# A hybrid decoder block on eight Trainium2 cores: the first half walked backwards, part of its sums kept in PSUM, and banks, temporaries and copy engines chosen by the list scheduler

## The chip, the cores and the metric

One Trainium2 chip, all eight NeuronCores, each running the same program on its own data. Core 2b+h takes half h (2048 tokens) of sequence b; there are four sequences of 4096 tokens. No core talks to another. The metric is the device time of the slowest core, in microseconds (us).

## The reference, cut to what matters

Model width is 1024, one layer, chunked gated linear attention (GLA) with 4 heads beside a short convolution, then a squared-ReLU MLP.

```python
h = modulate(rmsnorm(x, norm1_w), shift1, scale1)      # shift/scale from silu(c) @ w_ada
q, k, v, g, lr, cb, cc, cx, ga, gb = split(h @ w_in)
log_a = log_sigmoid(lr @ w_gate_up + b_gate) / 16      # per token and key channel
o = gla_chunked(q*dk**-0.5, k, v, log_a)               # S_t = diag(a_t) S_{t-1} + k_t^T v_t ; o_t = q_t S_t
y_a = (rmsnorm(o, gla_norm_w) * silu(g)) @ w_proj_a
y_b = (cb * causal_conv3(cc * cx)) @ w_proj_b
x = x + gate1 * ((sigmoid(ga)*y_a + sigmoid(gb)*y_b) @ w_out)
h2 = modulate(rmsnorm(x, norm2_w), shift2, scale2)
x = x + gate2 * (square(relu(h2 @ w_mlp1)) @ w_mlp2)
return rmsnorm(x, final_norm_w)
```

The GLA state S at the middle of the sequence is a decayed sum over all earlier tokens. A core of the second half needs it, and every core works it out from the first half of its sequence (a core of the first half multiplies the result by a flag of zero).

## The kernel before, in words

Tokens are worked on in chunks of 512. `x_prev` holds the first half of the sequence (chunks i = 0 to 3), `x_cur` the core's own half (chunks i = 4 to 7, called t = 0 to 3 there). Weights come as 1024x512 tiles, cast to bf16 by the transfer, through a ring of five buffers `wsl` on the GpSimd (POOL) DMA queue, in the order of `plan()`; activations come on the SyncE (SP) queue into `xb`.

*Front.* Four `w_ada` tiles give the shift and scale of the first norm. Until the last of them has landed no normalised chunk can be finished: chunk 0 keeps its transposes in four PSUM banks (`hold`), and scale and shift are applied when they are known.

*First half* (the loop over `i in range(4)`). For a chunk: `sq`/`xscale` normalise `xb` into `xn`; eight `tr_piece` transpose it on TensorE and evacuate with scale and shift into `hT`; `lr_piece` multiplies by the low-rank gate weights and splits the result into bf16 parts; `gate_pieces` multiplies by the gate weights, takes Exp and Ln on ScalarE, and sums along the chunk with a scan on VectorE (`Vscan`) into `Bt`. The decay to the chunk's end needs the scan's last column `nb`, so `e2 = exp(Bt/16 + nb)` follows, one ScalarE operation per head. `kprev` multiplies keys by `e2` into `kdT`; four `ktr` transpose these into `ke`; eight `m_piece` (4 heads x 2 halves of 512 columns) form `ke`^T `xn`. Each lands in a PSUM bank of its own and VectorE adds it to the running sum in SBUF, which decays by `dP`:

```python
Vstt(Mf.t[:, h, n * 512:(n + 1) * 512], Mf.t[:, h, n * 512:(n + 1) * 512], dP[:, h:h + 1], p_[:, :],
     ALU.mult, ALU.add, mk + pk + ["dP"], mk)
```

At the end `m_cast` casts `Mf` to bf16 on POOL, and `s0_pieces` turns it into the state.

*Second half*: `dense(t)` (q, k, v, gates of a chunk) woven with `gla_pieces(t-1)` (scores, state updates, outputs). Here `dense` uses three PSUM banks (`DB`, 5 to 7), the GLA phases the other five, each phase with its own.

*Rest*: convolution (`conv_piece`), silu gate, the merge, the output projection, and the MLP: per quarter of the hidden width `w1_stage` (relu on ScalarE, square on VectorE) and `w2_stage` (per 128 tokens two matmul groups, each evacuated by `add_x1`: one VectorE multiply out of PSUM and one add). In the last quarter `final_norm` takes the sum of squares and scales each 128 tokens, which are then stored; `w2_stage(3, 2)` stands between `w1_stage(3, 3)` and `w2_stage(3, 3)`.

*Order.* All operations are recorded with the buffers that they read and write. `Prog.finish` is a list scheduler: each engine looks at the first `WINDOW` of its operations that are left (24 on TensorE, 32 on ScalarE and VectorE), takes the one that can start first by planned costs (within `SLACK`, the oldest), and the order so found is written out per engine with semaphore waits. Banks (`bank`) and the six temporaries of 128x512 f32 (`tmp`) are dealt out in turn while recording, before anything is ordered. Helpers record the operations, so most lines of the profile are those of a helper: L314 is ScalarE's, L321, L324, L327, L336, L339 and L342 are VectorE's, L349 a matmul, L359 a transpose, L386 a weight transfer. Tiles tell the steps apart.

## Time and profile before

| what | value |
|---|---|
| median of three runs shown | 1330.69 us (lowest 1329.75) |
| the profiled execution, its own time | 1331.18 us |
| span of its slowest core (core 7) | 1329.6 us |
| spans of the eight cores | 1325.5 to 1329.6 us |
| busy: TensorE (PE), VectorE (DVE), ScalarE (ACT) | 1251.2, 756.8, 452.2 us |

All times below are from the start of core 7's span. What lies outside the span is 1.6 us.

### The profile page before, as it was taken

The numbers are of one execution on the slowest core, as the hardware profiler recorded it, in microseconds if no ns is written. First come the engines' busy times: TensorE is split into PE (matmuls) and PEld (weight loads), VectorE is DVE, ScalarE is ACT, GpSimd is POOL, SyncE is SP. The second block draws the span as 40 slices with busy tenths as digits, with TensorE's granted clock in tenths as the row PEclk, the third lists the DMA queues.
The fourth block names the chain that finished last, engine by engine and source line by source line (L and its number), as shares of the span: only waits on it lengthen the run. The fifth ranks groups of instructions, "written<-read, shape, count | busy, mean of one in ns | idle before, by whom it ended". The sixth has DMA issues, their size and how long they took to land.

```text
span 1329.6 us, 19215 instructions; the slowest of 8 cores (1325.5 to 1329.6 us)
## 1 busy us (share of the span) xinstructions
PE 1251.2 (94%) x6764; PEld 608.4 (46%) x6764; DVE 756.8 (57%) x1220; ACT 452.2 (34%) x950; POOL 95.3 (7%) x134
## 2 busy tenths in 40 slices
PE   0678999999999999999999999999999999999996
PEld 0334565555554444444444444544444444444442
DVE  2467835766675555433322325777666556665678
ACT  1476825766442222331111112543111221112333
POOL 2000101233320000000000000000000000000000
PEclk9789999999999999999999999999999999999999
DMA  9465511001634545322111238004303033031113
GB/s 177 115 189 171 155 49 64 1 1 33 111 57 75 92 79 104 64 44 52 32 32 33 47 66 267 1 1 80 64 1 64 0 64 64 1 64 32 65 64 127
DMA packets 18173, 93.18 MB, mean 70 GB/s; under 512 B 2352, under 2 KB 2448, under 8 KB 12192
## 3 DMA queue, kind: packets, MB, share of 16 engines
q0 software_dynamic: 7632, 52.46, 22.2%
q1 hardware_dynamic: 10448, 39.50, 8.6%
q8 instruction: 55, 0.90, 0.3%
q14 instruction: 38, 0.31, 0.1%
HBM read 135.93 MB, written 8.39 MB: 109 GB/s over the span
## 4 chain that ended last, share of the span: by engine, by line
PE 88%; DVE 3%; ACT 3%; DMA 3%; issue 2%; POOL 0%; DVEq 0%; ACTq 0%; POOLq 0%
PE psf L349 86%; DMA wsl<-w_ada 3%; PE psf L359 2%; ACT Bt L314 1%; DVE Bt L342 1%; ACT hT L314 1%; DVE tmp L321 1%; ACT tmp L314 0%; DVE Mf L336 0%; DVE x L336 0%; ACT v L314 0%; DVE tmp L339 0%; ACT on L314 0%; DVE xn L327 0%; DVE kdT L336 0%
## 5 line engine op out<-in xcount | busy, mean ns | idle before, releaser
L349 PE MATMUL psf<-hT,wsl 128*128 128x512 bf16 x2944 | 659.5, 380 | 8.1 <-ACT hT L314 2.7
L349 PEld LDWEIGHTS psf<-hT,wsl 128*128 128x128 bf16 x2944 | 286.2, 98 | 350.7 <-issue 15.3
L314 ACT ACTIVATE tmp<-psf 128x512 f32<-128x512 f32 (+1 forms) x272 | 158.8, 584 | 588.6 <-PE psf L349 588.2
L349 PE MATMUL psf<-wsl,aT 128*128 128x512 bf16 x1024 | 223.3, 379 | 0.0
L349 PEld LDWEIGHTS psf<-wsl,aT 128*128 128x128 bf16 x1024 | 100.2, 98 | 120.5
L321 DVE TENSOR_TENSOR aT<-tmp 128x512 bf16<-128x512 f32 x128 | 88.6, 692 | 115.3 <-ACT tmp L314 113.6
L321 DVE TENSOR_TENSOR tmp<-tmp,psf 128x512 f32<-128x512 f32 (+1 forms) x72 | 45.2, 628 | 152.2 <-ACT tmp L314 152.2
L321 DVE TENSOR_TENSOR x<-x,tmp 128x512 f32<-128x512 f32 x160 | 110.6, 692 | 16.9 <-DVE tmp L321 2.9
L321 DVE TENSOR_TENSOR tmp<-psf,g2b 128x512 f32<-128x512 f32 x128 | 88.3, 690 | 27.4 <-PE psf L349 27.4
L336 DVE SCALAR_TENSOR_TENSOR tmp<-ub,cst,tmp 128x512 f32<-128x512 f32 x64 | 48.1, 751 | 32.3 <-ACT tmp L314 29.1
L330 POOL TENSOR_SCALAR S_bf<-S,dec 128x256 bf16<-128x256 f32 x60 | 55.1, 935 | 142.6 <-DVE S L336 75.9
L349 PE MATMUL psf<-wsl,hT 128*128 128x512 bf16 x256 | 60.1, 379 | 2.0 <-ACT v L314 1.2
L359 PE MATMUL psf<-ident,xn 128*128 128x128 bf16 x352 | 28.3, 230 | 35.3 <-DVE xn L327 33.7
L349 PE MATMUL psf<-cbuT,wsl 128*128 128x512 bf16 x256 | 60.5, 379 | 0.0
L349 PE MATMUL psf<-ogT,wsl 128*128 128x512 bf16 x256 | 60.5, 379 | 0.0
L349 PE MATMUL psf<-wsl,zT 128*128 128x512 bf16 x256 | 55.9, 379 | 0.0
L386 POOL DMA_DIRECT2D wsl<-w x16 | 8.4, 528 | 480.4 <-PE psf L349 480.4
L359 PEld LDWEIGHTS psf<-ident,xn 128*128 128x128 bf16 x352 | 23.7, 103 | 41.4 <-issue 37.9
L336 DVE SCALAR_TENSOR_TENSOR ogT<-ogT,cst,tmp 128x512 bf16<-128x512 bf16 x32 | 24.0, 752 | 31.5 <-ACT tmp L314 31.5
L321 DVE TENSOR_TENSOR ub<-tmp,psf 128x512 f32<-128x512 f32 x32 | 22.0, 687 | 33.5 <-PE psf L349 30.6
L314 ACT ACTIVATE hT<-psf,modT,a1T 128x512 bf16<-128x512 bf16 x40 | 30.0, 780 | 26.5 <-DVE a1T L321 13.1
L349 PEld LDWEIGHTS psf<-ogT,wsl 128*128 128x128 bf16 x256 | 25.1, 98 | 30.2
(156 smaller groups left out, 1050.5 us busy)
## 6 DMA issues: line engine op xcount, KB each, us to landing
wsl<-w POOLq DMA_DIRECT2D x16, 1024.0 KB, 9.7
wsl<-w_ada POOLq DMA_DIRECT2D x12, 1024.0 KB, 12.0
xb<-x_prev SPq DMA_DIRECT2D x16, 512.0 KB, 7.0
xb<-x_cur SPq DMA_DIRECT2D x16, 512.0 KB, 5.6
wsl<-w_merge POOLq DMA_DIRECT2D x8, 1024.0 KB, 9.0
x<-x_cur SPq DMA_DIRECT2D x16, 512.0 KB, 10.6
out<-x SPq DMA_DIRECT2D x15, 512.0 KB, 2.7
wsl<-w_conv POOLq DMA_DIRECT2D x8, 768.0 KB, 12.9
```

The source lines that it names most:

```text
L314: P.op("act", lambda e: e.activation(out=out, in_=in_, func=func, **kw), r, w, cost=0.19 + 0.00083 * size(in_) + (0.2 if "accum_out" in kw ...
L321: V(lambda e: e.tensor_tensor(out=out, in0=a, in1=b, op=op), out, r, w)
L330: P.op("pool", lambda e: e.tensor_scalar_mul(out=out, in0=a, scalar1=s), r, w, cost=0.27 + 0.0026 * size(out))
L336: V(lambda e: e.scalar_tensor_tensor(out=out, in0=a, scalar=s, in1=b, op0=op0, op1=op1, **kw), out, r, w)
L342: V(lambda e: e.tensor_tensor_scan(out=out, data0=d0, data1=d1, initial=0.0, op0=ALU.mult, op1=ALU.add), out, r, w, each=0.0022)
L349: ins = e.matmul(out=o, lhsT=l, rhs=rh, start=st, stop=sp_)
L359: ins = e.transpose(out=o, in_=i, identity=idn[:, :])
L386: P.op("pool", lambda e: e.dma_start(out=dst, in_=src), list(after), [("w", j % NW)], dma=f"w{j % NW}", cost=6.5)
```

## The change

Six things, each quoted from the diff below without its indentation (nearly all of the program body moved into a function `record(P, place)`, which is called twice).

1. `x_prev` is handed over with its tokens in reverse order. The decay from a token to the end of the half is then a running sum from the first token seen, so the scan carries on from chunk to chunk (`Bx`, one column wider, starting at the last value of the chunk before), `e2` depends on no later token, and earlier sums never have to be rescaled. `nb`, `dP` and the update of `ks` per chunk go; `weights(i)` computes `e2` for two heads by one operation.
2. The sums of the left 512 columns of `Mf` stay in four PSUM banks through all four chunks (accumulating matmuls). The right 512 columns are copied out at chunk 0 and added by VectorE afterwards. Chunk 3 writes bf16 `Mb` at once; `m_cast` goes.
3. The order of the first half: from chunk 1 on, transposes, low-rank product, normalising of the chunk after next and gates of the next chunk are recorded ahead of the chunk's `kprev`. For the first two chunks `rstd` is taken per 128 tokens.
4. `bank`, `tmp` and the pairs `tmp2` are placed by the list scheduler: an operation that touches one first takes the free one that was released earliest; unless it is the oldest left on its engine, one must stay free. The pools of fixed banks go.
5. Evacuations written with `AV` can go to ScalarE or VectorE; the scheduler takes VectorE where ScalarE would start more than `MARGIN` later.
6. `x_prev`'s first four loads go to the POOL queue. At the end `w1_stage(3, 3)` is woven with `w2_stage(3, 2)`, and the last 128 tokens are finished in halves (`last_subtile`), the store of one half on the ScalarE queue. `lr_piece` needs one cast less.

```diff
+    def schedule(self, sizes):
...
+        def fit(i, oldest):
+            t, got = 0.0, []
+            for k in first[i]:
...
+                if len(av) <= (0 if oldest else sizes[kind][1]):
+                    return None, None
+                b = min(av, key=lambda b: max(fr[b:b + w]))
...
+                    if len(engs) > 1:
+                        other = engs[1 - engs.index(e)]
+                        if max(free[other], ready[i]) < st + (MARGIN if e == engs[1] else 0.0):
+                            continue
...
-        for i in order:
-            self.emit(*self.ops[i][:5])
...
-        Mf = B("Mf", [4, 1024], F32, oD + 12 * KB)
+        Bx = B("Bx", [4, 514], F32, oD + 12 * KB)
+        Mf = B("Mf", [4, 512], F32, oD + 20 * KB + 256)
...
+        def AV(out, in_, r, w, scale=None, bias=None):
...
+            P.op(("act", "dve"), (lambda e: e.activation(out=out, in_=in_, func=func, **kw), av), r, w,
+                 cost=(0.19 + 0.00083 * size(in_), 0.13 + 0.0008 * size(in_)))
...
-        def bank(pool=(0, 1, 2, 3, 4, 5, 6, 7)):
-            i = rr.get(pool, 0)
...
+        def bank():
+            b, k = where("ps")
+            return psf[b], k or [("bank", b)], psb[b]
...
-        xload(0)
+        xload(0, eng="pool")
...
+            if i < 2:
+                A(lnv[:, s:s + 1], ss[:, s:s + 1], AF.Ln, [("ss", s)], [("lnv", s)], scale=1.0 / D, bias=EPS)
+                A(rstd[:, s:s + 1], lnv[:, s:s + 1], AF.Exp, [("lnv", s)], [("rstd", s)], scale=-0.5)
...
-                if kc % 2 and (i > 4 or kc % 4 == 3):
-                    Vts(hT.t[:, sl, kc, :], pb[:, 0:512], a1T[:, kc:kc + 1], modT[:, kc:kc + 1], ALU.mult, ALU.add,
-                        rd, hk(sl, kc))
...
+                AV(hT.t[:, sl, kc, :], pb[:, 0:512], rd, hk(sl, kc), scale=a1T[:, kc:kc + 1], bias=modT[:, kc:kc + 1])
...
-                        Vscan(Bt.t[:, g_, :], done1[:, 0:1].to_broadcast([128, 512]), Bt.t[:, g_, :], gk + ["done1"], gk)
-                        Vts(nb[:, g_:g_ + 1], Bt.t[:, g_, 511:512], -1.0 / 16.0, None, ALU.mult, ALU.bypass, gk, [("nb", g_)])
+                        Vscan(Bx.t[:, g_, 1:513], done1[:, 0:1].to_broadcast([128, 512]), Bt.t[:, g_, :],
+                              gk + ["done1"] + Bx.k((g_ * 514, 1)), Bx.k((g_ * 514 + 1, 512)), initial=Bx.t[:, g_, 0:1])
...
+        def weights(i):
+            for h in (0, 2):
+                e2, e2k = tmp2()
+                A(e2[:, :, :], Bx.t[:, h:h + 2, 0:512], AF.Exp, Bx.k((h * 514, 1028)), e2k, scale=-1.0 / 16.0)
...
-                MM([(p_[:, :], ke[0].t[:, h, s * 128:(s + 1) * 128], xn.t[:, s, n * 512:(n + 1) * 512], s == 0, s == 3)
-                    for s in range(4)], ke[0].k((h * 512, 512)) + xn.k(), pk)
...
+                if n == 0:
+                    if i == 0:
+                        mbank[h] = bank()
+                    p_, pk, _ = mbank[h]
+                else:
+                    p_, pk, _ = bank()
+                MM([(p_[:, :], ke[0].t[:, h, s * 128:(s + 1) * 128], xn.t[:, s, n * 512:(n + 1) * 512],
+                     s == 0 and (n == 1 or i == 0), s == 3 and (n == 1 or i == 3)) for s in range(4)],
+                   ke[0].k((h * 512, 512)) + xn.k() + (pk if n == 0 and i else []), pk)
...
+                elif i == 0:
+                    AV(Mf.t[:, h, :], p_[:, :], pk, mk)
+                elif i < 3:
+                    Vtt(Mf.t[:, h, :], Mf.t[:, h, :], p_[:, :], ALU.add, mk + pk, mk)
+                else:
+                    Vtt(Mb.t[:, h, 512:1024], Mf.t[:, h, :], p_[:, :], ALU.add, mk + pk, bk)
...
-            for h in range(4):
-                run([kprev(i, h)] + ([tr[2 * h], tr[2 * h + 1]] if i else []))
...
+            if i:
+                run(tr + [lr_piece(i + 1)] + norm + gs[0:2] + ks_[0:2] + gs[2:4] + ks_[2:4])
+            else:
+                run(ks_)
...
+                run(ms[0:2] + tr + [lr_piece(i + 1)] + norm + gs)
...
+            if i < 3:
+                weights(i + 1)
+            run(ms)
...
+        def last_subtile(a_):
+            s, c = 15, 3
+            for n, parts in ((0, ((0, 512),)), (1, ((0, 256), (256, 256)))):
...
-        for i in range(4, 16):
-            w1_stage(i // 4, i % 4)
-            w2_stage((i - 1) // 4, (i - 1) % 4)
-        w2_stage(3, 3)
+        for i in range(4, 15):
+            run(w1_stage(i // 4, i % 4))
+            run(w2_stage((i - 1) // 4, (i - 1) % 4))
+        weave(w1_stage(3, 3), w2_stage(3, 2))
+        run(w2_stage(3, 3))
...
+        planned = Prog()
+        record(planned, None)
+        order, place = planned.schedule({"ps": (8, 1), "tmp": (NTMP, 1)})
+        P = Prog()
+        record(P, place)
+        P.emit_all(order)
...
-        m["x_prev"] = np.ascontiguousarray(x[b, 0:TOK].reshape(16, 128, D))
+        m["x_prev"] = np.ascontiguousarray(x[b, 0:TOK][::-1].reshape(16, 128, D))
```

## Rows read from the trace of the kernel before

**Rows 1.** The page's span in 40 equal slices (33.2 us each), busy tenths

```profile
PE   0678999999999999999999999999999999999996
```

**Rows 2.** Chain that ended last, in order of time: start, us, what

```profile
834.93 1.79 PE psf L359 x32
...
918.05 391.97 PE psf L349 x1816
```

**Rows 3.** Busy time by stretches: PE, PEld, DVE, ACT, POOL, PE clock, DMA share, GB/s

```profile
44.30:159.50 115.20, 93.31 (x516) 44.99 (x517) 81.74 (x157) 82.13 (x145) 4.57 (x7) 0.90 0.55 159
101.00:159.50 58.50, 51.10 (x306) 25.38 (x305) 48.47 (x93) 43.46 (x78) 3.48 (x5) 1.00 0.60 176
160.00:400.00 240.00, 231.84 (x1539) 133.21 (x1538) 152.97 (x284) 128.53 (x346) 61.45 (x68) 1.00 0.21 46
400.00:1318.00 918.00, 918.00 (x4548) 423.06 (x4546) 501.19 (x738) 228.69 (x437) 19.53 (x37) 1.00 0.28 59
```

**Rows 4.** Timeline of the front, PE: start, us, instructions, idle before and its releaser

```profile
39.24 0.97 PE L349 MATMUL psf<-cact_bf,wsl 128*128 128x1 bf16 x32 [1.06 <-DMA wsl<-w_ada]
...
44.30 3.57 PE L349 MATMUL psf<-hT,wlr 128*128 128x512 bf16 x8 [4.09 <-ACT hT L314]
```

**Rows 5.** Busy time by stretches of 10 us, the last before `w_ada` landed

```profile
30.00:40.00 10.00, 6.75 (x158) 6.72 (x159) 3.30 (x9) 0.00 (x0) 0.00 (x0) 0.98 1.01 172
```

**Rows 6.** Timeline of the first half, PE alone

```profile
61.06 0.58 PE L359 MATMUL psf<-ident,kdT 128*128 128x128 bf16 x4 [4.36 <-DVE kdT L336]
...
75.45 1.89 PE L349 MATMUL psf<-hT,wlr 128*128 128x512 bf16 x8
...
83.65 1.02 PE L349 MATMUL psf<-tmp,wg 128*128 128x512 bf16 x4 [1.31 <-DVE tmp L321]
...
159.55 3.62 PE L349 MATMUL psf<-hT,wsl 128*128 128x512 bf16 x16
```

**Rows 7.** Busy time by stretches of 2 us, PE alone, one of each slow stretch

```profile
46.00:48.00 2.00, 2.00 (x6) 0.50 1.01 367
...
68.00:70.00 2.00, 2.00 (x13) 0.50 0.98 377
...
98.00:100.00 2.00, 2.00 (x12) 0.50 0.67 139
```

**Rows 8.** Groups by shape, 44 to 152 us: count, busy us, mean ns, idle before

```profile
L314 ACT ACTIVATE hT<-psf,modT,a1T 128x512 bf16<-128x512 bf16 x25 | 18.7, 781 | 7.4 <-PE psf L359 7.4
L336 DVE SCALAR_TENSOR_TENSOR Mf<-Mf,dP,psf 128x512 f32<-128x512 f32 x24 | 17.1, 743 | 7.5 <-PE psf L349 6.7 <-ACT dP L314 0.8
...
L314 ACT ACTIVATE tmp<-Bt,nb 128x512 f32<-128x512 f32 x16 | 10.9, 721 | 0.4 <-DVE nb L324 0.2
...
L314 ACT ACTIVATE Bt<-Bt 128x1024 f32<-128x1024 f32 x8 | 8.5, 1061 | 0.5 <-ACT Bt L314 0.4
...
L324 DVE TENSOR_SCALAR hT<-psf,a1T,modT 128x512 bf16<-128x512 bf16 x8 | 4.2, 540 | 1.1 <-PE psf L359 1.1
```

**Rows 9.** Timeline of the last MLP stages, PE alone

```profile
1277.03 13.98 PE L349 MATMUL psf<-hT,wsl 128*128 128x512 bf16 x64
1290.85 27.79 PE L349 MATMUL psf<-wsl,aT 128*128 128x512 bf16 x128
```

**Rows 10.** Timeline of the last MLP stages, ACT alone

```profile
1291.11 0.60 ACT L314 ACTIVATE tmp<-psf 128x512 f32<-128x512 f32 x1 [1.13 <-PE psf L349]
```

**Rows 11.** Timeline of the last MLP stages, DVE alone, to its end

```profile
1291.81 0.69 DVE L321 TENSOR_TENSOR aT<-tmp 128x512 bf16<-128x512 f32 x1 [1.03 <-ACT tmp L314]
...
1319.38 1.28 DVE L336 SCALAR_TENSOR_TENSOR x<-x,rstd,fnw 128x1024 f32<-128x1024 f32 x1
...
1322.76 0.69 DVE L321 TENSOR_TENSOR x<-x,tmp 128x512 f32<-128x512 f32 x1
1323.36 1.28 DVE L336 SCALAR_TENSOR_TENSOR x<-x,rstd,fnw 128x1024 f32<-128x1024 f32 x1
1325.38 1.41 DVE L336 SCALAR_TENSOR_TENSOR x<-x,rstd,fnw 128x512 f32<-128x512 f32 x2 [0.74 <-ACT rstd L314]
```

More of the change, by code:

```diff
@@ L53, in finish @@
         last_w, readers, sem_last = {}, {}, {}
+        users, first = {}, [[] for _ in range(n)]
+        touch = [[] for _ in range(n)]
         for i, (eng, fn, reads, writes, dma, cost) in enumerate(self.ops):
@@ new lines, in piece, with run @@
+                def piece(h):
+                    def run():
+                        f(h)
+                        if h == 3 and not prev:
+                            last()
+                    return run
+                return [(0.25, piece(h)) for h in range(4)]
+            def weights(i):
+                for h in (0, 2):
+                    e2, e2k = tmp2()
+                    A(e2[:, :, :], Bx.t[:, h:h + 2, 0:512], AF.Exp, Bx.k((h * 514, 1028)), e2k, scale=-1.0 / 16.0)
+                    e2p[h] = (e2[:, 0, :], e2k)
+                    e2p[h + 1] = (e2[:, 1, :], e2k)
@@ new lines, in run @@
+            def run(ps):
+                for _, f in ps:
+                    f()
+            for s in range(4):
+                sq(0, s)
+                xscale(0, s)
+            for g in range(8):
+                Vcopy(wlr[:, :, g * 16:(g + 1) * 16], wlrs.t[:, :, :], wlrs.k(), ["wlr"])
+            part = [wgp[1][0][:, :].bitcast(BF16)[0:16, j * 512:(j + 1) * 512] for j in range(2)] + [
+                wgp[2][0][:, :].bitcast(BF16)[0:16, 0:512]]
+            pk_ = [wgp[1][1], wgp[1][1], wgp[2][1]]
@@ new lines, in record, with cw_ap @@
+            for j in range(3):
+                Vtt(ks[:, :], ksp[:, 0:4] if j == 0 else ks[:, :], ksp[:, j * 4 + 4:j * 4 + 8], ALU.add,
+                    [("ksp", 0), ("ksp", j + 1), "ks"], ["ks"])
+            d0 = dense(0)
+            run(d0[0:12])
+            weave(d0[12:], s0_pieces())
+            for t in range(1, 4):
+                weave(gla_pieces(t - 1), dense(t))
+            done_w(4)
+            def cw_ap(m, j):
+                c = C_CW + m * 3 + j
+                return cst[:, c:c + 1]
@@ new lines, in record @@
+            for s in range(8):
+                o_sub(s)
+                if s == 5:
+                    tr2(0)
+            run(w1_stage(0, 0))
+            tr2(1)
+            for s in range(8, 12):
+                o_sub(s)
+            run(w1_stage(0, 1))
+            tr2(2)
+            for s in range(12, 16):
+                o_sub(s)
+            done_w(2)
+            run(w1_stage(0, 2))
+            tr2(3)
+            P.op("sp", lambda e: e.dma_start(out=fnw.t[:, :], in_=fnwb_d), [], fnw.k(), dma="c4")
@@ new lines, in record @@
+            run(w2_stage(0, 0))
+            run(w1_stage(0, 3))
+            run(w2_stage(0, 1))
+            run(w2_stage(0, 2))
+            for i in range(4, 15):
[3 more added lines that the diff above has]
+            run(w2_stage(3, 3))
+            done_w(2)
+            flush()
+            assert wi[0] == len(plan_), wi
+            P.op("sp", None, [("out", s) for s in range(15)] + [("out", 15, n) for n in range(2)], [])
```

1558 lines of the change are left out of this document (778 added, 780 removed).

## The prediction

> **What bounds the kernel now.** I read the 40 slices first. PE stands at nine tenths in all but the first four and the last [rows 1]: what the change can give back lies at the ends. The table of busy time by stretches makes that exact [rows 3]. From 400 to 1318 us PE is busy in all of 918 us, and the chain of waits has one PE piece of 392 us there [rows 2]; that stretch, 69% of the span, can only lose. So the account has four other parts:
>
> - Front, 0 to 44.3 us. PE's first dense work waits for `hT`, which waits for the fourth `w_ada` tile; that landed at 39.2 [rows 4], with the DMA engines at share 1.01 in the ten us before [rows 5].
> - First half, 44.3 to 159.5 us (115.2 us). The low-rank product of chunk 0 begins it [rows 4], the first second-half projection ends it [rows 6].
> - Second half, 160 to 400 us: PE idle 240 - 231.8 = 8.2 us [rows 3].
> - Tail: the last MLP stages begin at 1290.85 and hold 128 matmuls [rows 9]; at 1.7275 us for 8 (64 take 1290.85 - 1277.03 = 13.82) PE ends at 1318.5. The span ends at 1329.6, so the tail is 11.1 us.
>
> How much of the first half is PE's own work? Groups of 8 matmuls of 512 columns: 5 of `lr_piece`, 2.5 of gates (20 single ones), 16 of `kprev`, 16 of `m_piece` (32 x 4 matmuls): 39.5 x 1.7275 = 68.2 us. Transposes: 192 at 1.79/32 us [rows 2] = 10.8. The eight f32 transposes of `special_front` are taken as 1.2, 2.7 times the bf16 price. Together 80.2 us at the full clock. So 35 us of 115.2 are lost: 21.9 idle (115.2 - 93.3 busy [rows 3]) and 13 in which PE counts as busy but gives less, most of it in three stretches at half the clock (about 44 to 50, 60 to 70 and 95 to 101 us; one row of each in rows 7). Where 8 dense matmuls take 1.73 us at 2.4 GHz, two us at 1.2 GHz hold 6 matmuls [rows 7]. Each slow stretch follows a gap of PE: 4.09 us before 44.3 [rows 4], 4.36 us before 61.06 [rows 6].
>
> Where the gaps come from: chunk 0's keys wait for its gates (gates, Exp, Ln, scan, `nb`, `e2`, `kdT`; the transposes of `kdT` come at 61.06), and chunk 1's low-rank product runs only at 75.45 and its gates at 83.65 [rows 6], so the same wait returns before chunk 1's keys. From 101 us on PE is busy 51.1 of 58.5 us at the full clock [rows 3]: 13% lost.
>
> **The change part by part.** The profiled execution took 1331.2 us (span 1329.6 and 1.6 outside); the sum is made on that, and the median, 1330.7, lies 0.5 below.
>
> *Front.* x of chunk 0 moves from SP's queue to the head of POOL's, so `sq`, `xscale` and the held transposes come earlier. The same bytes must pass before the fourth `w_ada` tile, with the engines full. Four more issues on POOL lie ahead of the weights, but beside x's own transfer. I take 0; bounds -2 (x no longer shares) to +2 us (issue delays that show).
>
> *DVE and ACT in the first half.* They are busy 81.7 and 82.1 us there [rows 3]. Removed: 32 accumulating operations on `Mf` at 0.743 [rows 8] = 23.8 us, replaced by 12 adds at 0.69 (an add of two f32 tiles of 512 columns [rows 11]) and 8 copies at 0.54 to 0.78 (the two prices of an evacuation of 512 columns [rows 8]): 8.3 + 5.3 = 13.6, so 10 less. `e2`: 16 x 0.721 becomes 8 x 1.061 (a 1024-column Ln as the nearest row [rows 8]): 3 less. `nb`, `dP`, a cast per chunk go; six extra pairs of Ln and Exp for `rstd` and three one-column copies come: about even. Total 163.9 - 13 = 151, or 75 each if `AV` evens them out. That is below PE's 80.2: PE becomes the bound if nothing waits. Every copy that goes to DVE is also cheaper, 0.540 against 0.781 [rows 8]. Where this stays on the engines that do not end last it is worth nothing by itself; what it gives is that PE's waits shorten.
>
> *Start of the first half.* The entry is as before: PE idle until about 44.3, half clock until about 50, cost 2.9 us (5.7 us of busy time at half speed). The split's chain is one cast shorter. `e2` for two heads must now wait for two scans, so the first `kdT` comes about a microsecond before or after 60. What changes is what PE has meanwhile: with `rstd` per 128 tokens the second x chunk can be normalised as its tiles land (they do so beside `w_k`, before 50 us if the DMA engines keep the 367 GB/s of 46 to 48 us [rows 7]), so transposes and low-rank product of chunk 1 fit into 56 to 63 us, and its gates come near 68 instead of 83.65 [rows 6]. PE then has chunk 0's `m_piece` (6.9 us) and its own transposes (0.9) until chunk 1's `e2`, some 8 us after its gates. I count 5 us of waiting in place of the 4.4 at 61 and what follows; bounds 1 to 12 (the old pattern with its half clock).
>
> *Steady part.* Work left after that is about 54.6 of the 80.2 us. I keep the loss at the rate of before, 13% [rows 3]: 54.6/0.874 - 54.6 = 7.9 us. For less: lighter DVE and ACT, gates one chunk ahead. For more: four of eight banks are held by the sums, and one of the rest must stay free for all but the oldest operation. Bounds 2 and 22.
>
> First half: 80.2 + 2.9 + 5 + 7.9 = 96.0 against 115.2: gain 19.2 us. x of later chunks stays on SP's queue, and each load waits only for `xscale` of its tile, as now; the POOL casts that go lie beside PE's work.
>
> *Second half.* 8.2 us idle. Three banks for `dense` become a share of eight, `Mb` needs no cast. I take a third, 2.5 us; bounds -4 (an order that suits GLA less) and +6.
>
> *Middle.* Nothing can be gained; the same scheduler with other placing can lose. I take 0; bound: rival 3.
>
> *Tail.* Two opposite terms. Weaving ends with the last `w1` group, and `w2_stage(3, 3)` needs its square at once: now relu starts 0.26 after the end of the matmul group and takes 0.60 [rows 9, 10], the square follows at 1291.81 and takes 0.69 [rows 11]: 1.65 us that `w2_stage(3, 2)` hides today and nothing hides then. Against it, DVE's period in `w2_stage` of the last quarter is 1323.36 - 1319.38 = 3.98 us per 128 tokens [rows 11] (four operations of 0.6 to 0.7 and the norm) where PE needs 3.455: eight in a row put DVE well behind PE (last add ends at 1322.76 + 0.69, 4.9 after PE), four put it some 3 behind (0.5 for each, and the norms that wait ahead of the last adds). The last sum of squares takes 512 columns instead of 1024 (0.60 against 1.06 in ScalarE's rows [rows 8, 10]), and one scaling of 512 instead of two in a row before the last store (0.7 [rows 11]). I count 4.9 - 3.0 + 0.4 + 0.7 = 3.0 gained, 1.65 lost: 1.3; bounds -1.5 and +3.5.
>
> Sum: 19.2 + 2.5 + 1.3 = 23.0; 1331.2 - 23.0 = 1308.2, and 0.5 less for the median: 1308.
>
> **The rivals.**
>
> *Rival 1, more is given back.* If chunk 1's gates come early enough, PE never idles long enough after 50 us to lose the clock again, and the steady loss falls to a few per cent: start 1.5, steady 3, first half 80.2 + 2.9 + 4.5 = 87.6, gain 27.6; second half 4; tail 1. 1331.2 - 32.6 - 0.5 = 1298. For it: PE's work of 80.2 us exceeds DVE's and ACT's 75, and from 101 us on the clock already holds at 1.00 [rows 3]. Against it: before, the same scheduler with all eight banks lost 13%.
>
> *Rival 2, banks or evacuations become the bound.* Four banks serve 25 uses per chunk (12 transposes, 4 gates, 9 groups). A use lasts fill, wait for a queue, evacuation and release: with 1.5 us of waiting about 4.2 us for a group (1.73 + 1.5 + 0.7 + 0.3) and 2.6 for a small one (0.2 instead of 1.73), 80 us over 4 banks, 20 per chunk; with 2.5 us of waiting 26. Then the first half takes about 4 x 25 + 8 = 108, gain 7; with 3 elsewhere 1321. For it: DVE and ACT stay busy about three quarters of the time, each a queue in order. Against it: the left sums need no bank of their own.
>
> *Rival 3, slower.* With four banks PE stops often, the clock stays at 1.2 GHz through much of the first half. Rows show the price: 6 matmuls in 2 us [rows 7]. At a share f of PE's work at half clock and 16 us of gaps the first half takes 80.2 (1 + f) + 16; it equals today's 115.2 at f = 0.24, and with f = 0.6 it is 144, 29 us more; less 3.8 given back elsewhere, 1356. For it: gaps of 4.1 and 4.4 us were each followed by a slow stretch [rows 4, 6, 7]. Against it: from 101 to 159 us gaps of 7.4 us in all left the clock at 1.00 [rows 3]. The Trainium skill, "TensorE: Matmul & The Clock Gate", section "A second HAM failure mode: psum-queue depth-cycling", says that a kernel that cycles through PSUM banks lets PE pause so often between matmul groups that its clock swings between half and full. By that rule the four banks would bring this rival; by the row of 101 to 159 us, where groups alternated with waits on eight banks, they do not, and no run here yet shows four.
>
> *Rival 4, it doesn't do what it says*: the scheduler works from planned costs, and a misplaced operation (an `AV` on an engine that is late, planned alike for 0.78 and 0.59) costs back the gain. This is rival 2's time by another road, and is counted there.
>
> **How the numbers follow.** Forecast 0.46; rival 1 0.25; rivals 2 and 4 0.21; rival 3 0.04; 0.04 for a loss of some 10 us in the middle or second half. The range leaves out 2 in 10: from 1298, rival 1's own, to 1322, past rival 2. Two per cent, about what a measurement here tells from no change, is 1304 below and 1357 above. Faster by more: rival 1 and an eighth of the forecast, 0.31. Slower by more: 0.03, most of rival 3. Same: 0.66.
>
> **What would show it.** The first query projection at about 140 us; chunk 1's gates before 72; one slow stretch of the clock, not three; DVE and ACT about 75 us each before that; PE full from about 375 us on; PE stopped once, 1.6 us, before the last `w2` stage, and a tail of about 8 us. Wrong would be: waits of PE for evacuations throughout the first half (rival 2), 0.50 in most 2-us rows there (rival 3), gaps after 400 us, or a fourth `w_ada` tile that lands at another time than 39 us.

## The result, and the profile after

The changed kernel takes 1321.02 us (median; lowest 1319.16) against 1330.69. The ratio is 0.9929, 95% interval 0.9912 to 0.9946: 0.7% faster, about 10 us where 23 were forecast. (In this case some executions ran with a lower clock on one die; all ratios, and the medians given with the experiments, leave them out, and where few others are left the profiled execution alone is used.)

The busy time of the changed kernel by stretches, core 5, the slowest; columns as in [rows 3]:

```profile
44.30:156.30 112.00, 93.06 (x516) 45.90 (x517) 78.73 (x137) 75.32 (x130) 2.14 (x4) 0.92 0.57 163
101.00:156.30 55.30, 47.01 (x276) 23.58 (x274) 41.75 (x74) 35.16 (x58) 1.05 (x2) 0.97 0.65 186
160.00:400.00 240.00, 238.76 (x1598) 138.17 (x1598) 151.89 (x283) 128.00 (x345) 60.98 (x68) 1.00 0.23 51
400.00:1290.00 890.00, 889.56 (x4401) 409.81 (x4399) 486.63 (x716) 215.85 (x409) 18.46 (x35) 1.00 0.27 58
```

Against [rows 3], VectorE and ScalarE are lighter in the first half, nearly as forecast (78.7 and 75.3 us busy for 81.7 and 82.1), but PE is idle 18.9 of 112.0 us there, and from 101 us on it loses 15% where it lost 13. The second half went from 8.2 us idle to 1.2. The PE timeline, against [rows 6] and [rows 9] (start, us, instructions, idle before and its releaser; L429 is a matmul, L439 a transpose, L374 a ScalarE operation, L415 an `AV` on ScalarE, and in the kernels below these numbers shift by up to two):

```profile
61.77 0.58 PE L439 MATMUL psf<-ident,kdT 128*128 128x128 bf16 x4 [5.37 <-DVE kdT L396]
...
73.94 1.89 PE L429 MATMUL psf<-hT,wlr 128*128 128x512 bf16 x8
...
80.44 0.38 PE L429 MATMUL psf<-tmp,wg 128*128 128x512 bf16 x1
...
87.09 5.15 PE L429 MATMUL psf<-hT,wsl 128*128 128x512 bf16 x16 [1.23 <-ACT hT L415]
...
104.96 0.61 PE L439 MATMUL psf<-ident,xn 128*128 128x128 bf16 x8
108.68 0.61 PE L439 MATMUL psf<-ident,xn 128*128 128x128 bf16 x8 [3.12 <-ACT hT L415]
...
156.37 3.62 PE L429 MATMUL psf<-hT,wsl 128*128 128x512 bf16 x16
...
1294.56 15.68 PE L429 MATMUL psf<-wsl,aT 128*128 128x512 bf16 x72 [1.97 <-DVE aT L381]
```

Chunk 1's gates begin at 80.4, not before 72; the first query projection at 156.4, not 140. The gap ahead of the first `kdT` transposes is a microsecond longer than before, and a new one stands at 105.6 to 108.7. What PE waited for there is seen on ScalarE:

```profile
102.19 1.06 ACT L374 ACTIVATE Bt<-Bt 128x1024 f32<-128x1024 f32 x1
105.43 1.06 ACT L374 ACTIVATE hT<-xb 128x1024 bf16<-128x1024 f32 x1 [2.18 <-DMA xb<-x_cur]
106.39 0.19 ACT L374 ACTIVATION_READ_ACCUMULATOR hT<-xb 128x1 f32 x1
106.72 1.06 ACT L374 ACTIVATE hT<-xb 128x1024 bf16<-128x1024 f32 x1
107.69 0.19 ACT L374 ACTIVATION_READ_ACCUMULATOR hT<-xb 128x1 f32 x1
107.78 0.76 ACT L415 ACTIVATE hT<-psf,modT,a1T 128x512 bf16<-128x512 bf16 x1
```

ScalarE, which works in order, stands before the square of x(4)'s first tile until that has landed; the evacuation (L415) for which PE waits is queued behind two squares. The clock is at half speed after each of these gaps, and from about 88 us on behind a run of short stops before evacuations (0.2 to 1.2 us, the last one in the row at 87.09, where 16 matmuls take 5.15 us instead of 3.62). 2-us stretches of PE (busy, clock, DMA share, GB/s; compare [rows 7]):

```profile
64.00:66.00 2.00, 1.81 (x6) 0.50 0.23 70
...
88.00:90.00 2.00, 2.00 (x6) 0.50 1.01 414
112.00:114.00 2.00, 2.00 (x6) 0.50 1.04 385
1296.00:1298.00 2.00, 2.00 (x6) 0.50 0.65 262
```

The cores no longer agree. The view of the cores has spans of 1312.9 to 1319.5 us; cores 0, 3, 5 and 6 have a gap of 2.0 to 3.2 us near 108, the other four one of 0.8:

```profile
core 4: 1312.9 us, clock 0.983
core 5: 1319.5 us, clock 0.991
```

So the kernels below are compared by sections of PE's timeline, each the median of the eight cores of the profiled execution (us): first half, from chunk 0's low-rank product to the first f32 query product (two query groups, 3.45 us, after the first query projection); second half, to the last `hTh` product of the convolution; rest, to the end of PE; tail, to the end of the span. In kernels 4, 8 and 9 one of the two query groups comes behind the first f32 query product. So that the sections hold the same work, its 1.7 us are counted to their first half and not to their second. Core 2 of kernel 8:

```profile
145.89 1.95 PE L431 MATMUL psf<-h32T,w32q 128*128 128x128 f32 x16
147.67 1.89 PE L431 MATMUL psf<-hT,wsl 128*128 128x512 bf16 x8
```

```text
kernel                      first half  second half   rest    tail    span   ratio to before
before                         117.3       352.0      803.7   11.0   1327.3
changed                        113.3       342.2      807.4    9.3   1315.9   0.9929
 1 squares of chunk 1 first    114.0       342.4      805.6   10.0   1316.2   0.9918
 2 filler on PE                113.4       342.2      808.2    9.2   1316.3   0.9938
 3 sums not held in PSUM       111.1       342.3      805.6    9.3   1312.8   0.9882
 4 x(4) planned late           114.3       342.3      805.8    9.9   1316.0   0.9930
 5 two x buffers               114.3       342.6      806.1    9.3   1317.0   0.9913
 6 combined                    108.9       342.2      803.8   10.0   1310.0   0.9867
 7 combined, filler            108.6       342.2      803.8   10.0   1309.2   0.9855
 8 and x(5) planned late       103.4       342.1      804.4   10.3   1305.0   0.9806
 9 and squares first           100.2       342.1      804.4   10.9   1302.0   0.9791
10 copies pinned               113.5       343.1      805.8    9.9   1317.4   -
11 fixed bank pools            114.2       346.8      806.1    9.9   1321.0   0.9967
12 both                        113.7       345.9      807.8    9.3   1320.5   0.9959
13 and temporaries in turn     115.7       348.4      805.6    9.9   1324.3   0.9961
14 no weave                    114.6       342.2      804.4   12.2   1317.5   0.9927
15 last w2 piece held back     113.8       342.2      804.4   10.2   1315.5   -
```

Kernels with an untouched first half (the changed one and 10 to 15) give 113.3 to 115.7 for it, so a microsecond or two there is no effect. The expectations quote 112.9 for the changed kernel; on four cores the low-rank product begins before 44 us, and counted from its start the median is 113.3. The ratios' intervals reach about 0.002 to either side.

### The profile page after: what moved, and what is told of

Read it like the earlier page. It is cut to its first block, busy times and chain, and to the rows that moved or that the text cites. A ratio compares the mean times of both kernels' runs of the same rounds, so it can differ in the third digit from the quotient of the medians.

```text
span 1319.5 us, 19276 instructions; the slowest of 8 cores (1312.9 to 1319.5 us)
## 1 busy us (share of the span) xinstructions
PE 1250.9 (95%) x6772; PEld 611.2 (46%) x6772; DVE 751.3 (57%) x1203; ACT 441.7 (33%) x936; POOL 89.4 (7%) x133
## 4 chain that ended last, share of the span: by engine, by line
PE 91%; DMA 3%; DVE 2%; ACT 2%; issue 2%; POOL 0%; DVEq 0%; ACTq 0%; POOLq 0%
PE psf L429 88%; DMA wsl<-w_ada 3%; PE psf L439 2%; ACT Bt L374 1%; DVE Bx L422 1%; ACT hT L415 0%; DVE tmp L381 0%; ACT hT L374 0%; ACT tmp L374 0%; DVE S L396 0%; DVE x L381 0%; DVE h32T L384 0%; DVE x L396 0%; POOL xb L498 0%; DVE scb L381 0%
## 5 line engine op out<-in xcount | busy, mean ns | idle before, releaser
L429 PE MATMUL psf<-hT,wsl 128*128 128x512 bf16 x2944 | 661.0, 380 | 2.5 <-ACT hT L415 1.7
L429 PEld LDWEIGHTS psf<-hT,wsl 128*128 128x128 bf16 x2944 | 287.4, 98 | 344.2 <-issue 9.4
L374 ACT ACTIVATE tmp<-psf 128x512 f32<-128x512 f32 (+1 forms) x232 | 135.1, 582 | 532.1 <-PE psf L429 530.8
L429 PE MATMUL psf<-wsl,aT 128*128 128x512 bf16 (+1 forms) x1032 | 225.7, 379 | 2.0 <-DVE aT L381 2.0
L429 PEld LDWEIGHTS psf<-wsl,aT 128*128 128x128 bf16 x1032 | 101.2, 98 | 123.6 <-issue 4.8
L381 DVE TENSOR_TENSOR aT<-tmp 128x512 bf16<-128x512 f32 x128 | 88.6, 692 | 118.5 <-ACT tmp L374 113.3
L381 DVE TENSOR_TENSOR x<-x,tmp 128x512 f32<-128x512 f32 (+1 forms) x161 | 110.7, 688 | 16.8 <-DVE tmp L381 2.9
L429 PE MATMUL psf<-ogT,wsl 128*128 128x512 bf16 x256 | 60.5, 379 | 0.0
L429 PE MATMUL psf<-cbuT,wsl 128*128 128x512 bf16 x256 | 60.5, 379 | 0.0
L429 PE MATMUL psf<-wsl,hT 128*128 128x512 bf16 x256 | 59.8, 379 | 0.0
L429 PE MATMUL psf<-wsl,zT 128*128 128x512 bf16 x256 | 55.9, 379 | 0.0
L415 ACT ACTIVATE tmp<-psf 128x512 f32<-128x512 f32 (+1 forms) x38 | 22.7, 597 | 77.3 <-PE psf L429 77.3
L439 PE MATMUL psf<-ident,xn 128*128 128x128 bf16 x352 | 26.7, 233 | 22.1 <-DVE wlr L419 17.2
L429 PEld LDWEIGHTS psf<-ogT,wsl 128*128 128x128 bf16 x256 | 25.1, 98 | 30.2
L429 PEld LDWEIGHTS psf<-cbuT,wsl 128*128 128x128 bf16 x256 | 25.1, 98 | 30.2
```

The lines of the kernel that those rows point to most:

```text
L374: P.op("act", lambda e: e.activation(out=out, in_=in_, func=func, **kw), r, w, cost=0.19 + 0.00083 * size(in_) + (0.2 if "accum_out" in kw ...
L381: V(lambda e: e.tensor_tensor(out=out, in0=a, in1=b, op=op), out, r, w)
L415: P.op(("act", "dve"), (lambda e: e.activation(out=out, in_=in_, func=func, **kw), av), r, w, cost=(0.19 + 0.00083 * size(in_), 0.13 + 0.0 ...
L429: ins = e.matmul(out=o, lhsT=l, rhs=rh, start=st, stop=sp_)
L439: ins = e.transpose(out=o, in_=i, identity=idn[:, :])
```

## The experiments

**1. Squares of chunk 1 ahead of chunk 0's gates.** The first theory was the order on ScalarE: the planner books x(1) behind `w_k`, so three of chunk 1's four squares stand among and behind chunk 0's gates, although the tiles have landed (recorded first, the squares run from 48.4 to 54.0 us and wait for no load).

```diff
+                         ..., cost=0.4 if i == 1 else 1.7)
...
+            for s in range(4):
+                sq(1, s)
+                xscale(1, s)
             run([lr_piece(0)])
             run(gate_pieces(0))
...
+                if i == 0:
+                    run(tr + [lr_piece(i + 1)] + gs)
                 run(kt[0:2] + sp_ + kt[2:4])
```

> Of the changed kernel, only the order of ScalarE's and VectorE's work at the start of the first half is altered: the squares and scalings of chunk 1 are recorded ahead of chunk 0's low-rank product and gates, and planned as if their x had landed, and chunk 1's transposes, low-rank product and gates go ahead of the transposes of chunk 0's keys. Theory (the order on ScalarE cost the start): chunk 1's gates move from 80.4 to before 72 us, PE's waits at 61 and 68 to 80 us shrink, the first query projection comes 6 to 10 us before 156.4, the time is 1311 to 1316. Rival (four held banks are what stops PE): the gates move but the waits come back at later chunks, the first query projection stays within 2 us of 156.4 and the time is 1319 to 1322.

The PE timeline of its slowest core:

```profile
64.17 0.58 PE L439 MATMUL psf<-ident,kdT 128*128 128x128 bf16 x4 [3.18 <-DVE kdT L396]
...
72.88 1.03 PE L429 MATMUL psf<-tmp,wg 128*128 128x512 bf16 x4
...
89.69 1.01 PE L439 MATMUL psf<-ident,xnC 128*128 128x128 bf16 x8 [1.79 <-ACT hT L415]
...
148.62 0.38 PE L439 MATMUL psf<-ident,kdT 128*128 128x128 bf16 x4 [1.79 <-ACT lnv L374]
...
149.95 8.29 PE L429 MATMUL psf<-xn,ke 128*128 128x512 bf16 x24 [0.95 <-DVE h32T L384]
```

and ScalarE there:

```profile
87.72 1.06 ACT L374 ACTIVATE hT<-xb 128x1024 bf16<-128x1024 f32 x1 [1.60 <-DMA xb<-x_prev]
```

The gates come 7.6 us earlier and the first half is no shorter (114.0 for 113.3). Chunk 0's keys come 2.4 us later. Between 84 and 94 us ScalarE stands before squares of x(3) that has not landed (on all eight cores, 0.2 to 1.8 us at a time), here with an evacuation of chunk 2's transposes behind it: the wait of the changed kernel, one load earlier. On this core the last products run at half clock (8.29 us for 24 matmuls that take 5.34 at full) behind two more waits. The ratio, 0.9918, is that of the changed kernel within its interval. The outcome is the rival's: the waits come back later. As a sole cause the theory fell.

**2. Filler on PE.** If the clock is what costs, matmuls in the gap should bring it back.

```diff
                     run(ks_)
+                    dummy(wk_[:, 0, 0:128], hT.t[:, slot_of(0), 0, :], 24, [wkk] + hk(slot_of(0)))
```

> 24 matmuls of 512 columns (a product that nobody reads) are put on PE between chunk 0's key products and the transposes of its keys, where PE stood for 5.4 us. Theory (the gap takes the clock, and the clock costs more than the gap): the stretch 62 to 69 us runs at clock 1.00 in place of 0.50, the work between the first key transposes and chunk 1's low-rank product takes 3 to 4 us less, first query some 3 us earlier, ratio 0.990 to 0.991. Rival (evacuations and VectorE set the pace there, the clock is beside the point): clock 1.00 but the same times, ratio 0.993.

Clock and timeline of PE, core 2:

```profile
66.00:68.00 2.00, 2.00 (x33) 1.00 1.04 338
```

```profile
52.63 8.80 PE L429 MATMUL psf<-hT,wsl 128*128 128x512 bf16 x39
...
101.76 0.61 PE L439 MATMUL psf<-ident,xn 128*128 128x128 bf16 x8
109.44 1.01 PE L439 MATMUL psf<-ident,xn 128*128 128x128 bf16 x8 [7.07 <-ACT hT L415]
```

and ScalarE there:

```profile
106.19 1.06 ACT L374 ACTIVATE hT<-xb 128x1024 bf16<-128x1024 f32 x1 [6.14 <-DMA xb<-x_cur]
```

On this core the clock stays at 1.00 from 50 us on, PE reaches chunk 3's transposes 3.2 us earlier than on the changed kernel's slowest core (101.76 for 104.96), and the gap there is 7.07 us for 3.12: all is given back at x(4), which lands no earlier (106.2 for 105.4). On the other cores the gap there is 1.5 to 6.0 us. The rival has the result, not the reason: the slow clock does cost 3 us, and they are lost again 40 us later.

**3. Sums not held in PSUM.** The left sums go to SBUF like the right ones.

```diff
-                    if n == 0:
-                        if i == 0:
-                            mbank[h] = bank()
-                        p_, pk, _ = mbank[h]
-                    else:
-                        p_, pk, _ = bank()
+                    p_, pk, _ = bank()
...
+                    elif i < 3:
+                        Vtt(M_, M_, p_[:, :], ALU.add, mk + pk, mk)
```

> The sums of the left halves are no longer held in PSUM: each product takes a bank of the common eight and VectorE adds it in SBUF, as for the right halves. That gives four banks back and adds 16 evacuations of 512 columns for 4 (some 8 us of work on VectorE and ScalarE in the first half). Theory (order, not banks): the first half gets no shorter, first query projection at 156 to 160 us, time 1320 to 1325. Rival (the four held banks starve PE): first query projection at 151 or earlier, time 1316 or less.

The ratio, 0.9882 (0.9866 to 0.9899), lies below the changed kernel's interval. Of the 3.1 us of the median core's span the first half has 2.2 (111.1, below all kernels with an untouched one), though VectorE has 12 more adds there; 1.8 lie in the rest, where the stop at the end is shorter (see 14 and 15), and 0.9 are lost ahead of the first half. Busy time by stretches, core 3:

```profile
120.00:140.00 20.00, 18.34 (x116) 9.40 (x114) 15.89 (x30) 14.48 (x22) 0.00 (x0) 1.00 0.84 234
140.00:152.00 12.00, 12.00 (x70) 6.16 (x68) 11.79 (x25) 9.68 (x18) 0.00 (x0) 1.00 0.01 2
```

With eight banks this core's PE is full from 131 us on, while the x(4) gap stays (2.3 to 6.4 us on the eight cores). So the banks do count, some 2 us of the median core by themselves and 5.4 beside two x buffers (5 and 6: 114.3 and 108.9).

**4. x(4) planned late.** The planner then puts the evacuations ahead of x(4)'s squares.

```diff
-                         ..., cost=1.7)
+                         ..., cost=6.0 if i == 4 and s == 0 else 1.7)
```

> Only the planned duration of one load is changed: the first tile of x(4) counts 6.0 instead of 1.7 us, so that the planner puts the evacuations of chunk 3's transposes and the e2 Exps on ScalarE ahead of the squares of x(4). Theory (ScalarE, in order, stands before a late x(4) with PE's evacuations queued behind it): the gap of PE of 2 to 5 us near 107 to 110 us, which half of the cores show, is below 1 us on all; first query of the slowest core 3 us earlier, cores closer together, ratio to before 0.990 instead of 0.993. Rival (PE would wait there anyhow, for x(4)'s scaled tiles or for chunk 3's gates): the gap moves to a later place and the ratio stays at 0.993.

PE, core 0:

```profile
106.24 0.61 PE L439 MATMUL psf<-ident,xn 128*128 128x128 bf16 x8 [1.09 <-ACT hT L415]
...
122.96 0.38 PE L439 MATMUL psf<-ident,kdT 128*128 128x128 bf16 x4 [1.35 <-ACT Bt L374]
...
125.17 1.72 PE L429 MATMUL psf<-xnC,ke 128*128 128x512 bf16 x4 [1.25 <-ACT ke L415]
```

The gap is 1.1 us on all cores and new ones open at 123 and 125, where chunk 3's gates and `ke` evacuations now come late. The rival was right: 114.3, ratio 0.993.

**5. Two buffers for x.** Here x(2) and x(4) are loaded early instead.

```diff
+        xb2 = B("xb2", [4, 1024], F32, oB)
...
+            def xbuf(i):
+                return xb2 if i in (1, 3) else xb
...
+            xload(2, after=[("w", 4)])
```

> x(1) and x(3) get a second buffer (in the place where w32q comes later), so that x(2) and x(4) are loaded some 15 to 20 us earlier and no square stands before a late tile; nothing else is changed. Theory (what was gained at the start was given back at the late x(4), and behind it chunk 3's gates): no gap of PE above 1.5 us after 90 us, the time from chunk 0's low-rank product to the first f32 query falls from 112.9 (median of the eight cores) to 109 or less, ratio 0.990. Rival (x is not what sets the pace; the evacuations on ScalarE and VectorE with four banks are): the time from that product to the f32 query stays within 1.5 us of 112.9.

No square waits any more (no core shows a wait of ScalarE for a load from 60 to 150 us); the first half takes 114.3 us. PE's stops before evacuations are short, but the clock goes with them (core 5; 16 matmuls take 3.62 us at full clock):

```profile
110.48 0.38 PE L440 MATMUL psf<-ident,xn 128*128 128x128 bf16 x4 [0.31 <-ACT hT L416]
111.15 1.25 PE L440 MATMUL psf<-ident,xn 128*128 128x128 bf16 x8 [0.28 <-ACT hT L416]
112.49 6.11 PE L430 MATMUL psf<-hT,wsl 128*128 128x512 bf16 x16
```

The rival is right again, and its reason too: with x early, four banks are the limit, since with eight the same first half takes 108.9 us (6). Each limit removed alone shows another of nearly the same length.

**6 and 7. Combined, without and with the filler.** Experiments 3, 5 and 15 in one kernel; then 2 as well.

> The versions that helped, together: left sums added in SBUF with eight free banks, two buffers for x, the last piece of w2(3,2) held back behind the weave. Added up from their own runs: 1.9 us in the first half for the banks, 2 to 4 for x, 2.1 at the end, so a median core at 1308 to 1310 us and a ratio to before of 0.985 to 0.987. If the first half is bound by something that none of them touches, only the end's 2 us and the banks' 2 us remain: 0.988 to 0.989.

> The combined version with the 24 filler matmuls ahead of chunk 0's key transposes. In the changed kernel the filler kept the clock at full from 62 to 69 us, PE was 2 us earlier at chunk 1's gates and stood that much longer before chunk 3's transposes. Theory (with x early and banks free nothing takes it back): 2 to 3 us less than the combined version. Rival (the evacuations set the pace): the same time as the combined version within 1 us.

Ratios 0.9867 and 0.9855, which their intervals do not tell apart; the filler's 0.8 us on the median core is what its rival said. The first forecast came out (1310.0, 0.9867), though its term for x, 2 to 4 us, had gained nothing alone (5). PE is nearly full from 66 to 122 us (51.8 of 56.0 us on core 3), and what was gained meets the next late x. ScalarE and PE of the version without filler, core 3:

```profile
126.36 1.06 ACT L376 ACTIVATE hT<-xb 128x1024 bf16<-128x1024 f32 x1 [6.88 <-DMA xb<-x_cur]
```

```profile
131.51 2.72 PE L441 MATMUL psf<-ident,xn 128*128 128x128 bf16 x24 [8.48 <-ACT hT L417]
```

It is the wait of the changed kernel one chunk later: ScalarE stands before x(5) with chunk 4's evacuations behind it, 1.9 to 8.5 us on the eight cores.

**8 and 9. x(5) planned late; then also the squares of chunk 1 first.**

```diff
+                         ..., cost=10.0 if i == 5 and s == 0 else 1.7)
```

> The combined version with the filler (left sums in SBUF, two buffers for x, 24 filler matmuls, last piece of w2(3,2) held back), and in addition the first tile of x(5) planned with 10.0 instead of 1.7 us, so that its squares come after the evacuations of chunk 4's transposes. Theory (each gain was given back at a ScalarE instruction that stood before a late x): the gap of 3 to 8 us at 124 to 130 us goes on all cores, the time from the low-rank product to the f32 query is 100 to 103 us (median of the cores was 108.6), the span of a median core 1302 to 1304 us, the ratio 0.979 to 0.982. Rival (the chain of gates and keys is as long by itself): the wait moves on to the gates of chunk 4 or to h32T, 106 to 109 us, ratio 0.984 to 0.986.

> The same, with the squares and scalings of chunk 1 ahead of chunk 0's gates on ScalarE and VectorE and chunk 1's transposes ahead of chunk 0's key transposes (10 filler matmuls instead of 24, since PE has that work in the gap). Theory (earlier gates are worth something once nothing takes it back): 2 to 4 us less than the version with the 24 fillers, 97 to 101 us for the first half. Rival (chunk 0's keys come later for it and cost the same): within 1.5 us of that version.

Busy time of the first by stretches, core 2, and the cores of the second that ended first and last:

```profile
60.00:80.00 20.00, 17.82 (x134) 9.84 (x133) 17.25 (x34) 18.34 (x38) 1.08 (x2) 1.00 0.94 223
101.00:120.00 19.00, 17.98 (x108) 9.03 (x108) 16.32 (x29) 12.29 (x21) 0.00 (x0) 1.00 0.88 208
120.00:140.00 20.00, 18.69 (x125) 10.12 (x124) 15.86 (x29) 17.39 (x29) 0.00 (x0) 1.00 0.48 159
```

```profile
core 1: 1301.4 us, clock 0.986
...
core 6: 1303.1 us, clock 0.995
```

One planned duration takes 5.2 us out of the first half (108.6 to 103.4; 101.7 as the expectation counts it, up to the f32 query). Up to about 120 us PE does the same as without it (core 2); what goes is the gap and the half clock behind it. The squares first, worth nothing in experiment 1, now take 3.2 more (100.2), with 10 filler matmuls in place of 24. Ratios 0.9806 (0.9790 to 0.9821) and 0.9791 (0.9770 to 0.9812): both beat both kernels, 1307.18 and 1304.95 us against 1333.84 for the kernel before on the same chip. The two intervals overlap; it is the sections, alike on all eight cores, that tell the two apart. The cores agree again, within 2 us.

**10 to 13. What gave the second half.** The planner's three choices are put back one after the other: copy engines, bank pools, both, and both with the six temporaries in turn.

```diff
+                    AV(o, p_[:, :], pk, vk, pin="act")
...
+            GA, GU, GO, DB = (0, 1), (1, 3), (3, 5), (5, 8)
+                    p_, pk, _ = bank(DB)
...
+                    i, k = where("tmp", 1, (j, j + 1))
```

> In the second half and the convolution each copy out of PSUM goes to the engine it had before (v, low-rank product and convolution on ScalarE, key transposes on VectorE, the others in turn); the first half, the banks and the end stay as changed. Theory (the choice of the engine gave the second half's 9.7 us, since v on ScalarE was the longest wait of PE before): PE's idle time from 160 to 400 us goes from 1.2 back to 5 to 8 us, ratio 0.997 or more. Rival (the shared banks gave it): idle time stays below 2.5 us and the ratio within 0.001 of 0.993.

> In the second half the banks go by the fixed pools of before (1 for scores and transposes of the outputs, 2 for updates, 2 for outputs, 3 for projections, and the first conv groups on those 3); the copy engines stay free to choose. Theory of the banks: PE's idle time from 160 to 400 us goes from 1.2 to 5 us or more, ratio 0.997 or more. Theory of the copy engines: idle time below 2.5 us, ratio within 0.001 of 0.993.

> In the second half and the first conv groups both are put back: the fixed pools of banks and the fixed copy engines. Fixed pools alone gave back 4.4 of the second half's 9.5 us and fixed engines alone 0.9. Theory (either one relieves the other's waits): together 8 to 9.5 us come back, f32 query to first hTh product 186 to 188 us, ratio 0.999 to 1.001. Rival (the rest comes from something else, the temporaries or what the first half leaves behind): 183 to 185 us, ratio 0.997 to 0.998.

> Fixed pools, fixed copy engines, and from the second half on the six temporaries in turn as before. Theory (the temporaries hold the rest): f32 query to first hTh product 186 to 188 us, PE idle 6 us or more from 160 to 400 us. Rival (the rest lies in what the first half leaves behind, or in the order of the pieces): 181.5 to 183 us, as with banks and engines alone.

The second half takes 342.2 us with all three choices free, 343.1 with copies pinned, 346.8 with the pools, 345.9 with both, 348.4 with all three fixed, 352.0 before. To the first `hTh` product, as the expectations of 12 and 13 count it, the last three are 181.7, 184.2 and 187.8: 12 comes out below both of its forecasts, 13 between its two. PE's idle time from 160 to 400 us is 1.6 us in 10 (its rival) and 3.7 in 11, between the two bounds set for it. Waits of PE with fixed pools, 160 to 400 us (total, times, longest):

```profile
PE psf L430 <- ACT hT L416: 1.2, 3, 0.6
PE psf L440 <- ACT v L416: 1.2, 4, 0.4
```

Banks are the largest part (4.6 of 9.7 us), copy engines 0.9 in the median (0.4 to 3.0 on single cores); all three hold 6.1. For the other 3.6 no run shows a cause. Left are the order, what the first half leaves behind, and the bank within a pool, which the planner still chooses here and which was dealt out in turn before.

**14 and 15. The end.** The weave taken out; and the last piece of `w2_stage(3, 2)` kept for after the last `w1` group.

```diff
-            weave(w1_stage(3, 3), w2_stage(3, 2))
+            a33, b32 = w1_stage(3, 3), w2_stage(3, 2)
+            weave(a33, b32[:3])
+            run(b32[3:])
```

> The last w1 stage runs ahead of w2(3,2) again, not woven with it; the last 128 tokens stay split in halves. Theory (the weave costs 2.0 us of standing and 1.8 us of half clock after it): PE has no gap near its end and ends 3.8 us earlier in relation to the start of the last w1 stage; VectorE is further behind then, so the tail grows from 9.4 to as much as 11.3 us: time 1317 to 1319, PE at full clock from 400 us to its end. Rival (the weave pays, as forecast): the tail grows by 2 us or more and nothing is gained: 1321 to 1323.

> The last w1 stage is woven with three of the four pieces of w2(3,2); the fourth comes after the last w1 group, so that PE has two groups (3.46 us) while the last relu and square are made. Theory (the standing and the half clock behind it are the cost): no gap of PE before the last w2 stage, full clock, PE ends some 3.8 us earlier, and the tail stays near 9.4 to 10.4 us: time 1317 to 1318. Rival (VectorE's backlog is what counts there): the square of the last w1 group waits in VectorE's queue behind the adds and PE stops just the same: 1320 to 1321.

Without the weave PE ends 3.0 us sooner (rest 804.4 for 807.4), and the tail is 2.9 us longer: nothing is gained, as its rival had it. Some 1.3 of the 2.9 are an order of the planner: VectorE, core 0, puts the scaling of the 128 tokens before ahead of the very last add, for which the end waits (in the changed kernel it comes behind that add):

```profile
1314.49 1.27 DVE L396 SCALAR_TENSOR_TENSOR x<-x,rstd,fnw 128x1024 f32<-128x1024 f32 x1
1315.68 0.42 DVE L381 TENSOR_TENSOR x<-x,tmp 128x256 f32<-128x256 f32 x1
```

With one piece held back PE does not stop, and the tail grows by 0.8 only: 2.1 us better than the changed kernel on the median core. PE, core 1:

```profile
1290.70 17.45 PE L429 MATMUL psf<-wsl,aT 128*128 128x512 bf16 x88
```

The 3.0 us are a median of two groups of cores. All eight stand for 1.97 us in the changed kernel. On cores 2, 5, 6 and 7 half clock follows, and their rest is 808.2 us; on the other four it does not, and theirs is 806.5. PE of core 4 behind its stop, where core 5 has 0.50:

```profile
1289.60:1291.60 2.00, 1.99 (x10) 1.00 0.07 23
```

In kernels 1, 3, 4, 10 and 13, with the same end in the source, the planner's order gives a stop of 1.67 us, no core's rest is above 805.9, and rest and tail together take 814.9 to 815.7 us for 816.7 in the changed kernel, 816.6 without the weave and 814.7 before.

## Why the prediction was wrong

By the medians of the cores the change gave 4.0 us in the first half (forecast 19.2), 9.7 in the second (2.5), lost 3.7 in the rest and gained 1.7 in the tail (together +1.3 forecast for the end). On the profiled slowest cores the first half gave 3.2 and the whole 10.1.

*The step that failed* is "transposes and low-rank product of chunk 1 fit into 56 to 63 us, and its gates come near 68": they came at 80.4, since ScalarE had chunk 1's squares among and behind chunk 0's gates. But putting only that right gave nothing (1). The deeper fault is that the sum adds gains of one chain as if what follows would move up with them. Two of its terms do not hold. "x of later chunks stays on SP's queue ... as now" was costed at nothing; in the new order squares of a later x stand ahead of evacuations, the load lands when it lands, and what PE gains before it ends there, at x(3) in experiment 1 and at x(4) in experiment 2 (3.2 us earlier in, 4.0 longer standing). And the steady part kept the loss of before, 13%, with four of eight banks held: with the wait for x(4) gone the gates and evacuations of chunk 3 are as late (4, 5), and only with eight banks too does the first half fall, to 108.9 (6). There x(5) is late (6, 7). Only when all are gone does the gain show: 100.2 us in experiment 9 where the forecast was 96.0 + 3.45 = 99.5. That nearness is partly luck, since 9 has eight banks, a second x buffer and a filler that the forecast did not count. The forecast's own route, with four banks, remains untried, and no run takes the late loads away with four banks, chunk 1's gates early and the clock kept.

*Steady loss of 13%*: 15% measured from 101 us on, core 5, against [rows 3].

*Rival 1* had the mechanism of experiment 8 (no long gaps, clock at 1.00 from 60 us on, on seven of the eight cores), which the change itself does not reach. *Rival 2* named the time (1321) and a part of the cause: four held banks cost 2.2 us of the first half alone (3) and 5.4 once x comes early (5, 6). Its other part, evacuations that come late, is right in effect; in the changed kernel the longest of these waits came because a square stood before a load, but in 5 no square does, and PE stops before evacuations all the same. *Rival 3*: mean clock in the first half 0.92 where it was 0.90, and 0.97 from 101 us on where it was 1.00 [rows 3]; four banks did not bring it near the half. Stretches at half pace are five where one was forecast (near 46, 64, 88, 112 and 1296 us, core 5). By the rule of the Trainium skill ("TensorE: Matmul & The Clock Gate", section "A second HAM failure mode: psum-queue depth-cycling") pauses between groups swing the clock. Most slow stretches here stand behind one long gap with a cause of its own, and go when the gap does, with four banks (2) as with eight (8). The trace agrees with the rule in two places: near 88 us in the changed kernel, and in experiment 5, where stops of 0.2 to 0.9 us between transposes are followed by 6.11 us for 3.62 us of work. *Rival 4* came true in kind: the planner books x by a duration that the chip does not keep. One changed number was worth 5.2 us with the other limits gone (8), and nothing in the changed kernel itself (4).

*Second half*: right mechanism (banks), mis-sized: 2.5 for 9.7, of which 6.1 are traced to the planner's choices.

*Front and middle*: right (0.2 us later; PE idle 0.44 us from 400 to 1290, and the rest without a stop is 804.4 for 803.7).

*Tail*: the stall is near the forecast, 1.97 us for 1.65; the price of it was mis-sized, since half clock follows on half of the cores, the slowest among them, and PE loses 3.0 in the median (14, 15). VectorE's smaller lag gave 1.7 for the 3.0 counted. So the weave is worth nothing in the changed kernel where 1.3 was forecast; in the kernels with the shorter stop it was worth 0.9 to 1.7 against the kernel without it, which loses some 1.3 to an order of its own (14).

## What to carry to other kernels

An engine that works in order and waits for a load holds all that is queued behind it, so put the instructions on which TensorE waits ahead of the first reader of a load, and plan loads by when they land in a trace, not by their bytes. When one repair gains nothing, look where the time went and repair that too: filler, free banks and early x changed the first half by +0.1, -2.2 and +1.0 us alone, and with one late load planned right they took 10 us off it together. Compare all cores: the slowest may wait for a load that arrives in time on its neighbours.

## What was not expected of the hardware

- A stop of PE of 1.97 us near the end was followed by a stretch at clock 0.50 (6 matmuls in 2 us) on four cores and not on the other four. Against kernels 14 and 15, which have no stop there, it cost 3.8 us on the former and 2.1 on the latter.
- Cores that run one program differ by 6.6 us in one execution (1312.9 to 1319.5). Between the two ends of that range, cores 4 and 5, 1.0 us lies ahead of the first half, 3.9 in it, where core 5 waits for x(4) and runs at half clock behind the wait, and 1.7 in the slow stretch at the end. Without such waits the cores differ by 1.7 us (9).
- The recorded clock can miss a slow stretch: chunk 0's low-rank product runs at half pace on core 5 (6 matmuls in 2 us) with the clock shown as 1.00, where the kernel before shows 0.50 [rows 7], and so does core 4 of the changed kernel. So the mean clock of 0.92 above is a little too high. Two-us stretch of PE, changed kernel, core 5:

```profile
46.00:48.00 2.00, 2.00 (x6) 1.00 1.01 377
```
